# Scan units of the other half in rows 22 to 28, B and C tables used one to three rows sooner, and six weight casts issued earlier

## Chip, cores and metric

The kernel runs on the 8 cores of one Trainium2 chip. Each core works on 2048 positions of its own, and the metric is the time in microseconds (us) of the slowest core, as the median of several executions. Times inside the program are counted in us from the first instruction of the profiled execution, on its slowest core, core 4, unless another core is named.

## The reference, cut to what matters

One decoder layer has two branches on the same normalised input: sliding-window attention, and an S5 state space model (a diagonal complex recurrence over positions). A gated sum, an output projection and an FFN follow. The change is in the S5 branch and in the casts of the weights:

```
u = (rms_norm(x) @ w_in)[..., o3:o4]                 # 512 channels
lb_re, lb_im, bb_re, bb_im = s5_discretize(lam_re, lam_im, log_dt, b_re, b_im)
bu = einsum('gph,btgh->btgp', bb, ug)                # what each position adds to the state
h[t] = lb * h[t-1] + bu[t]                           # associative scan over positions
y = Re(C h) + D u;  z = gelu(y);  out = z * sigmoid(z @ w_glu + b_glu)
```

A sequence of 4096 positions is shared by two cores. Each core first runs the state alone over the other half's 2048 positions (only the state at their end is used), and then over its own half, where it needs the outputs as well.

## The kernel before, in words

The program has two blocks. The first computes the S5 branch, and the second (the main stage) does attention, merge and FFN for four tiles of 512 positions. No engine starts the second block before all have left the first.

The first block takes 34 rows x = 0 to 33. A row is a load of 128 positions: 0 to 15 are the other half, 16 gives the keys and values before the own half, 17 to 32 are the own half, and 33 is the 16 sample tokens. A list `order`, built at the start, gives the order of the steps for PE and ACT and the PSUM banks:

- `T` x+1: eight transposes of a row on PE (L950), two copies out on ACT (L796; in rows 16 to 22 the second is on DVE, L497), and then ACT's square sum (L787, which waits for the row's load) and root (L789) of row x+3 after `T` x.
- `U` x: the projection of row x on PE (L959). ACT writes it out scaled (L812, L807 for row 33). For the scale it needs the reciprocal of the root, which DVE takes in `root_inverse` (L485).
- `uTp`, `uTo`: transposes of the finished rows, of the other half and of the own one (PE L967, ACT L819). `uTo` 4 to 7 need all rows to 32.
- `B` q (q = 0 to 3): transposes of the table that `b_part(q)` computes on POOL (PE L978, ACT L825). `K` q: matmuls with the table of `c_part(q)` (PE L990, L992), with two ACT copies of the table ahead (`wd_out`, L831) and one behind (`k_out`, L836). `b_part` and `c_part` are six POOL operations of 128x1024 or 128x1088 each (L1141). Their buffers are single: `b_part(q)` waits after two operations for `B` q-1, and `c_part(q)` waits after one for `K` q-1 and its copies.
- `V` part, q: 32 matmuls (L1006) that give DVE the inputs of `scan_unit(part, q)`. Part 0 is the other half and part 1 the own.

A scan unit on DVE is four products with one input in PSUM (L612 to L615), two sums (L620, L621), eight scans (L635, L636) and six small operations (L648 to L654). In part 1 there are six more large ones for the output. Since an engine takes its instructions in order, the reciprocals that rows still need are put between: `scan_unit(0, 0, 25, 26)` takes those of rows 25 and 26 at two pauses within the unit (behind the four products, and after four of the eight scans). `Y` q (L1031 to L1037) needs unit (1, q) and the table `TT`: SP writes `kd` (after the fourth `k_out`), waits for it, and reads it back in eight loads (L414) behind row 33. The `Z` and `G` steps follow (L1061, L1070) and end with DVE L709.

POOL also issues the weight casts, which read float32 `wst` and write bf16 `wcast`, 512 KB written in each of them (`cast`, L1130). The main stage's SP loads tiles of `wcast` from there. Casts 0 to 13 go out in pairs behind the B and C parts. POOL then waits for `TT`, issues five loads for the main stage (L1195, L1196), and casts 14 to 19 behind them. Casts 20 to 49 belong to the main stage; its first ones follow its own loads, and the others are paced.

## Time and profile before

| what | value |
|---|---|
| time, median of 3 runs | 1254.49 us (1251.96 to 1255.64) |
| span of the profiled execution, slowest core | 1257.1 us (cores: 1240.4 to 1257.1) |
| the profiled execution's own time beside its span | none is listed apart; the span is 2.6 us over the median |
| PE, DVE, ACT, POOL busy over the span | 82%, 53%, 42%, 19% |
| granted TensorE clock, median of each die | 0.921 and 0.920 |
| first block | until 299.24 us |
| main stage | from 299.24 us to the end |

The shares are averages over the two blocks. PE is the busiest engine of the main stage, but not of the first block. So the first block has to be read by itself, from the timeline and the list of waits. A wait shown in brackets is idle time of that engine just before the instruction, with what ended it.

### The profile page before, as it was taken

The numbers are of one execution on the slowest core, as the hardware profiler recorded it, in microseconds if no ns is written. First come the engines' busy times: TensorE is split into PE (matmuls) and PEld (weight loads), VectorE is DVE, ScalarE is ACT, GpSimd is POOL, SyncE is SP. The second block draws the span as 40 slices with busy tenths as digits, with TensorE's granted clock in tenths as the row PEclk, the third lists the DMA queues.
The fourth block names the chain that finished last, engine by engine and source line by source line (L and its number), as shares of the span: only waits on it lengthen the run. The fifth ranks groups of instructions, "written<-read, shape, count | busy, mean of one in ns | idle before, by whom it ended". The sixth has DMA issues, their size and how long they took to land.

```text
span 1257.1 us, 21375 instructions; the slowest of 8 cores (1240.4 to 1257.1 us)
## 1 busy us (share of the span) xinstructions
PE 1027.6 (82%) x6399; PEld 565.6 (45%) x6486; DVE 668.0 (53%) x1308; ACT 522.8 (42%) x1099; POOL 235.1 (19%) x199
## 2 busy tenths in 40 slices
PE   2877665193758759999999999999999989789995
PEld 1445433162323325444445444444544458368842
DVE  4894278984334335564555565456555454334433
ACT  4877653085454226441445453063644133222202
POOL 0577385001033010311010121010021101000000
PEclk9898896596757879999999999999999999889998
DMA  8567814998937997994695346484343348134322
GB/s 242 146 130 147 151 36 74 107 179 181 152 68 174 161 178 199 177 183 171 187 272 145 105 134 173 157 244 144 123 131 121 122 164 254 51 118 152 128 92 69
DMA packets 56590, 186.67 MB, mean 148 GB/s; under 512 B 12160, under 2 KB 18464, under 8 KB 55296
## 3 DMA queue, kind: packets, MB, share of 16 engines
q1 hardware_dynamic: 43008, 128.88, 34.8%
q0 software_dynamic: 13472, 56.42, 25.5%
q8 instruction: 57, 0.93, 0.3%
q14 instruction: 53, 0.43, 0.1%
HBM read 204.85 MB, written 37.03 MB: 192 GB/s over the span
## 4 chain that ended last, share of the span: by engine, by line
PE 51%; DVE 8%; ACT 6%; issue 5%; DMA 3%; POOL 2%; DVEq 0%; ACTq 0%; POOLq 0%; SPq 0%
PE ps L2156 15%; PE ps L2117 11%; PE ps L2188 10%; PE ps L2134 4%; PE vv L2000 4%; DMA arena<-wcast 3%; DVE arena L1579 3%; ACT arena L1860 2%; PE ps L2172 2%; POOL arena L1445 2%; DVE arena L1590 1%; ACT arena L1949 1%; PE ps L1990 1%; PE ps L2095 1%; PE vv L2085 1%
## 5 line engine op out<-in xcount | busy, mean ns | idle before, releaser
L2156 PE MATMUL ps<-arena 128*128 128x512 bf16 (+1 forms) x1730 | 313.0, 340 | 2.3 <-ACT arena L1910 0.7
L2156 PEld LDWEIGHTS ps<-arena 128*128 128x128 bf16 x1760 | 170.7, 98 | 132.1 <-issue 4.6
L2117 PE MATMUL ps<-arena 128*128 128x512 bf16 (+1 forms) x792 | 149.6, 345 | 14.7 <-DMA arena<-wcast 6.9
L2188 PE MATMUL ps<-arena 128*128 128x512 bf16 (+1 forms) x626 | 138.1, 379 | 0.6
L1935 ACT ACTIVATE arena<-ps 128x512 f32<-128x512 f32 (+1 forms) x110 | 56.6, 514 | 168.8 <-PE ps L2156 156.8
L1445 POOL TENSOR_TENSOR arena<-arena 128x1024 bf16<-128x1024 f32 x32 | 60.4, 1891 | 308.3 <-DVE arena L1592 308.3
L2117 PEld LDWEIGHTS ps<-arena 128*128 128x128 bf16 x800 | 79.1, 100 | 79.9 <-issue 20.7
L1722 DVE SCALAR_TENSOR_TENSOR arena<-ps,arena 128x512 f32<-128x512 f32 (+1 forms) x92 | 63.6, 691 | 92.7 <-PE ps L2188 73.5
L1694 DVE SCALAR_TENSOR_TENSOR arena<-arena,ps 128x512 f32<-128x512 f32 (+1 forms) x110 | 64.3, 585 | 84.9 <-ACT arena L1935 82.8
L1698 DVE TENSOR_TENSOR arena<-ps,arena 128x512 bf16<-128x512 f32 (+1 forms) x110 | 64.7, 588 | 63.0 <-PE ps L2156 55.0
L2188 PEld LDWEIGHTS ps<-arena 128*128 128x128 bf16 (+1 forms) x638 | 61.7, 97 | 76.3 <-issue 2.1
L2134 PE MATMUL ps<-arena 128*128 128x512 bf16 (+1 forms) x264 | 67.5, 410 | 20.2 <-DMA arena<-wcast 12.5
L1949 ACT ACTIVATE arena<-arena 128x1024 bf16<-128x1024 f32 (+1 forms) x17 | 17.9, 1054 | 154.2 <-DVE arena L1722 153.3
L1502 POOL DMA_DIRECT2D y<-arena x16 | 8.5, 533 | 372.9 <-DVE arena L1733 372.9
L959 PE MATMUL ps<-arena 128*128 128x512 bf16 (+2 forms) x258 | 69.2, 412 | 6.4 <-ACT arena L812 5.7
L1860 ACT ACTIVATE arena<-vv,arena 128x256 f32<-128x256 f32 x128 | 58.9, 473 | 31.8 <-DVE arena L1584 20.6
L950 PE MATMUL ps<-identf,arena 128*128 128x128 f32 (+1 forms) x224 | 35.3, 304 | 44.4 <-DMA mg<-mask_g 20.3
L461 DVE TENSOR_TENSOR arena<-arena 128x16 f32<-128x16 f32 (+6 forms) x106 | 58.5, 552 | 18.2 <-ACT arena L882 7.7
L1642 DVE SCALAR_TENSOR_TENSOR arena<-arena,ps 128x512 f32<-128x512 f32 (+1 forms) x40 | 23.4, 584 | 83.1 <-PE ps L2117 39.8
L1141 POOL TENSOR_TENSOR arena<-arena 128x1024 f32<-128x1024 f32 x24 | 55.1, 2295 | 57.6 <-DVE arena L461 36.0
L1673 DVE SCALAR_TENSOR_TENSOR arena<-ps,arena 128x512 f32<-128x512 f32 (+1 forms) x34 | 23.5, 690 | 56.8 <-PE ps L2134 56.8
L2134 PEld LDWEIGHTS ps<-arena 128*128 128x128 bf16 (+1 forms) x272 | 27.3, 104 | 55.5 <-issue 31.1
(247 smaller groups left out, 1498.1 us busy)
## 6 DMA issues: line engine op xcount, KB each, us to landing
arena<-wcast SPq DMA_DIRECT2D x192, 512.0 KB, 4.7
wcast<-wst POOLq DMA_DIRECT2D x48, 512.0 KB, 14.9
arena<-xo POOLq DMA_DIRECT2D x32, 512.0 KB, 10.8
y<-arena POOLq DMA_DIRECT2D x16, 512.0 KB, 4.6
arena<-xp SPq DMA_DIRECT2D x14, 512.0 KB, 4.8
arena<-xo SPq DMA_DIRECT2D x13, 512.0 KB, 8.2
arena<-w_u SPq DMA_DIRECT2D x1, 2048.0 KB, 13.9
arena<-kd SPq DMA_DIRECT2D x8, 256.0 KB, 12.7
```

Source lines behind the costliest of these rows:

```text
L461: e.tensor_tensor(out=o, in0=a, in1=b, op=how).then_inc(S[name], 1)
L959: ins = e.matmul(ps[0:rows, 0:n], lhsT=xnT[x % 2][:, kc, 0:rows], rhs=w[:, kc, :], start=(kc == 0), stop=(kc == 7))
L1445: e.tensor_tensor(out=Pb[:, sl, :], in0=Sx[:, sl, :], in1=dn[:, sl].unsqueeze(2).broadcast_to([128, 4, 256]), op=ALU.mult).then_inc(S["pn" ...
L1694: did(e.scalar_tensor_tensor(out=tg[:, 0:n], in0=th[k % 2][:, 0:n], scalar=1.0, in1=pg[:, 0:n], op0=ALU.add, op1=ALU.mult), "hT")
L1698: did(e.tensor_tensor(out=hT[:, ft, lc:lc + n], in0=pu[:, 0:n], in1=tg[:, 0:n], op=ALU.mult), "hT")
L1722: mk["down", ti, hf, fgp, j] = did(e.scalar_tensor_tensor(out=xv, in0=ps[0:rows, :], scalar=0.5, in1=xv, op0=ALU.mult, op1=ALU.add), "down")
L1860: e.activation(out=Sx[:, i, :], in_=ps[:, h, :], func=AF.Exp, scale=0.125, bias=ngm[:, i:i + 1], accum_out=dn[:, i:i + 1])
L1935: e.activation(out=th[k % 2][:, 0:n], in_=pg[:, 0:n], func=AF.Tanh, scale=0.5).then_inc(S["th"], 1)
L2117: ins = e.matmul(ps[:, 0:n], lhsT=w[:, kc, dc], rhs=x[:, kc, c0:c0 + n], start=(kc == 0), stop=(kc == nk - 1))
L2134: ins = e.matmul(ps[0:rows, :], lhsT=mergedT[:, kc, j * 128:j * 128 + rows], rhs=wo[hf][kc // 4][:, kc % 4, :], start=(kc == 0), stop=(kc ...
L2156: ins = e.matmul(ps[:, 0:n], lhsT=w[:, kc, ff * 128:(ff + 1) * 128], rhs=h2T[:, kc, lc:lc + n], start=(kc == 0), stop=(kc == 7))
L2188: ins = e.matmul(ps[0:rows, :], lhsT=hT[:, fgp * 8 + kc, j * 128:j * 128 + rows], rhs=wd[kc // 4][:, kc % 4, :], start=(kc == 0), stop=(kc ...
```

## The change

Three tables set the steps now. `B` comes in rows 8, 12, 15 and 19 (before 9, 13, 17 and 21). `V` of part 0 comes in rows 22, 24, 26 and 28 (before 24, 27, 30 and 33). `K` comes in rows 23, 26, 29 and 32 (before 26, 29, 32, and the last one after `V` 1, 0). On DVE the four units of part 0 stand directly one behind the other, with reciprocals of two rows within each. On POOL the casts behind the four C parts are 2, 4, 6 and 2 (before 2, 2, 2 and 2), and none is left behind the loads for the main stage.

```
+        B_AT = (8, 12, 15, 19)
+        V_AT = (22, 24, 26, 28)
+        K_AT = (23, 26, 29, 32)
...
-            if x in (24, 27, 30, 33):
-                order.append(("V", 0, (24, 27, 30, 33).index(x)))
+            if x in V_AT:
+                order.append(("V", 0, V_AT.index(x)))
...
-        order += [("V", 1, 0), ("K", 3), ("V", 1, 1), ("V", 1, 2), ("V", 1, 3)]
+        order += [("V", 1, 0), ("V", 1, 1), ("V", 1, 2), ("V", 1, 3)]
...
             root_inverse(24)
             scan_unit(0, 0, 25, 26)
-            root_inverse(27)
-            scan_unit(0, 1, 28, 29)
-            root_inverse(30)
-            scan_unit(0, 2, 31, 32)
+            scan_unit(0, 1, 27, 28)
+            scan_unit(0, 2, 29, 30)
+            scan_unit(0, 3, 31, 32)
             root_inverse(33)
-            scan_unit(0, 3)
             scan_unit(1, 0)
...
             for q in range(4):
                 c_part(q)
-                cast(e, 2 * q + 6); cast(e, 2 * q + 7)
+                for n in ((6, 7), (8, 9, 10, 11), (12, 13, 14, 15, 16, 17), (18, 19))[q]:
+                    cast(e, n)
...
             e.dma_start(out=wqk, in_=w_qkv).then_inc(S["wqk_in"], 16)
-            for n in range(14, 20):
-                cast(e, n)
```

In the changed file the same lines of the first block stand one to three further down (L950 is L951, L1006 is L1007, L485 is L488).

PE from row 22 on, before: the first row is `U` 22, L1093 is the turn of row 16's keys, and the L1006 is `V` 0, 0, which stands behind `U` 24.

```order
L959 MATMUL ps<-arena 128x512 x8
L950 MATMUL ps<-identf,g1t 128x128 x8
L959 MATMUL ps<-arena 128x512 x8
L1093 MATMUL vv<-identb,arena 128x128
L950 MATMUL ps<-identf,arena 128x128 x8
L959 MATMUL ps<-arena 128x512 x8
L1006 MATMUL vv<-arena 64x128 x32
L950 MATMUL ps<-identf,arena 128x128 x8
L959 MATMUL ps<-arena 128x512 x8
L967 MATMUL ps<-identb,arena 128x128 x8
```

The same place now, again from `U` 22: L1007 is `V`, and L991 with L993 is `K` 0.

```order
L960 MATMUL ps<-arena 128x512 x8
L1007 MATMUL vv<-arena 64x128 x32
L951 MATMUL ps<-identf,g1t 128x128 x8
L960 MATMUL ps<-arena 128x512 x8
L1094 MATMUL vv<-identb,arena 128x128
L991 MATMUL ps<-ssm_mem,arena 32x256 x8
L993 MATMUL ps<-arena,identf 128x16
L951 MATMUL ps<-identf,arena 128x128 x8
L960 MATMUL ps<-arena 128x512 x8
L1007 MATMUL vv<-arena 64x128 x32
```

`V` 0, 0 has moved two rows up, `V` 0, 1 now stands behind `U` 24, and `K` 0 has moved from row 26 to row 23.

PE from row 33's projection (16 positions) to the end of the `V` steps, before: `V` 0, 3, the sample transposes, `uTo` 4 to 7, `V` 1, 0, `K` 3, and `V` 1, 1 to 1, 3.

```order
L990 MATMUL ps<-ssm_mem,arena 32x256 x8
L992 MATMUL ps<-arena,identf 128x16
L959 MATMUL ps<-arena 16x512 x8
L1006 MATMUL vv<-arena 64x128 x32
L1100 MATMUL ps<-identb,arena 128x16 x32
L967 MATMUL ps<-identb,arena 128x128 x32
L1006 MATMUL vv<-arena 64x128 x32
L990 MATMUL ps<-ssm_mem,arena 32x256 x8
L992 MATMUL ps<-arena,identf 128x16
L1006 MATMUL vv<-arena 64x128 x96
```

The same place now, where the first two rows are `K` 3 and no step of the other half is left behind row 33:

```order
L991 MATMUL ps<-ssm_mem,arena 32x256 x8
L993 MATMUL ps<-arena,identf 128x16
L960 MATMUL ps<-arena 16x512 x8
L1101 MATMUL ps<-identb,arena 128x16 x32
L968 MATMUL ps<-identb,arena 128x128 x32
L1007 MATMUL vv<-arena 64x128 x128
```

What moved is `V` 0, 3 (to row 28) and `K` 3 (to row 32).

POOL from the end of the last C part to the end of the block, before (L1130 are casts, L1183 is the load of w_glu, L1195 and L1196 are the loads for the main stage):

```order
L1141 TENSOR_TENSOR ssm_mem<-ssm_mem 128x1088
L1130 DMA wcast<-wst 16x16384 x2
L1183 DMA arena<-w_glu 128x2048
L1195 DMA arena<-xo 128x1x1024 x4
L1196 DMA arena<-w_qkv 128x6144
L1130 DMA wcast<-wst 16x16384 x6
```

POOL now, from the end of `c_part(2)` on:

```order
L1142 TENSOR_TENSOR ssm_mem<-ssm_mem 128x1088
L1131 DMA wcast<-wst 16x16384 x6
L1142 TENSOR_TENSOR ssm_mem<-arena 128x1088 x2
L1142 TENSOR_TENSOR ssm_mem<-ssm_mem 128x1088
L1142 TENSOR_TENSOR ssm_mem<-arena 128x1088 x2
L1142 TENSOR_TENSOR ssm_mem<-ssm_mem 128x1088
L1131 DMA wcast<-wst 16x16384 x2
L1185 DMA arena<-w_glu 128x2048
L1197 DMA arena<-xo 128x1x1024 x4
L1198 DMA arena<-w_qkv 128x6144
```

The group of six casts that stood last on POOL is gone. Six stand ahead of the last C part where two did, and four behind `c_part(1)`.

## Rows read from the trace of the kernel before

**Rows 1.** Timeline, from row 33 to the own half: start, duration, engine, line, operation, idle.

```profile
198.98 0.68 ACT L807 ACTIVATE arena<-ps,arena 16x512 bf16<-16x512 f32 x1 [2.13 <-PE ps L959]
...
206.75 1.92 PE L1006 MATMUL vv<-arena 128*64 128x128 bf16 x32 [1.26 <-ACT arena L819]
...
212.54 0.69 DVE L612 TENSOR_TENSOR arena<-vv,arena 128x512 f32<-128x512 f32 x1
```

**Rows 2.** Timeline of DVE where the first block ends, core 4.

```profile
290.73 0.23 DVE L709 TENSOR_TENSOR ssm_mem<-arena 128x64 bf16<-128x64 f32 x1 [0.64 <-ACT arena L937]
299.24 0.14 DVE L1737 MEMSET arena<- 128x24 f32 x3 [8.28 <-PEq L1200]
```

**Rows 3.** The same place on core 7.

```profile
293.39 0.14 DVE L1737 MEMSET arena<- 128x24 f32 x3 [2.44 <-PEq L1200]
```

**Rows 4.** Last state output, core 4 (line 425): timeline row, then issue to landing.

```profile
264.71 21.22 SPq L425 DMA_DIRECT2D sims<-arena  x1
...
DMA to landing us min/median/max: 34.6/34.6/34.6
```

**Rows 5.** Casts 14 to 19, core 4 (line 1130): timeline row, then issue to landing.

```profile
251.34 3.02 POOL L1130 DMA_DIRECT2D wcast<-wst  x6
...
DMA to landing us min/median/max: 25.2/36.6/44.0
```

**Rows 6.** Timeline: first instruction of units 0, 1 and 3, last of 0 and 1.

```profile
146.46 0.69 DVE L612 TENSOR_TENSOR arena<-vv,arena 128x512 f32<-128x512 f32 x1 [24.02 <-PE vv L1006]
...
153.82 0.16 DVE L654 TENSOR_TENSOR arena<-arena 128x4 f32<-128x4 f32 x1
...
159.81 0.69 DVE L612 TENSOR_TENSOR arena<-vv,arena 128x512 f32<-128x512 f32 x1 [5.76 <-PE vv L1006]
...
176.31 0.16 DVE L654 TENSOR_TENSOR arena<-arena 128x4 f32<-128x4 f32 x1
...
200.28 0.69 DVE L612 TENSOR_TENSOR arena<-vv,arena 128x512 f32<-128x512 f32 x1 [3.95 <-PE vv L1006]
```

**Rows 7.** Scans of unit 1 beside POOL's table work, in the timeline.

```profile
170.77 3.22 DVE L635 TENSOR_TENSOR_SCAN arena<-arena 128x128 f32<-128x128 f32 x1
...
171.55 2.15 POOL L1141 TENSOR_TENSOR ssm_mem<-arena 128x1088 f32<-128x1088 f32 x1
...
174.28 0.40 DVE L635 TENSOR_TENSOR_SCAN arena<-arena 128x128 f32<-128x128 f32 x1
```

**Rows 8.** POOL's start on the rest of `c_part(1)`, and the casts behind it.

```profile
158.10 2.14 POOL L1141 TENSOR_TENSOR ssm_mem<-arena 128x1088 f32<-128x1088 f32 x1 [19.97 <-ACT arena L831]
...
170.51 1.02 POOL L1130 DMA_DIRECT2D wcast<-wst  x2
```

**Rows 9.** Three places between rows 16 and 24, in the timeline.

```profile
99.26 1.09 PE L950 MATMUL ps<-identf,arena 128*128 128x128 f32 x4 [7.61 <-DVE arena L497]
...
127.23 1.68 PE L959 MATMUL ps<-arena 128*128 128x512 bf16 x7
...
137.43 1.06 ACT L787 ACTIVATE arena<-arena 128x1024 bf16<-128x1024 f32 x1 [6.46 <-DMA arena<-xo]
```

**Rows 10.** PE at `V` 0, 0 and at `K` 0, in the timeline.

```profile
145.13 1.08 PE L1006 MATMUL vv<-arena 128*64 128x128 bf16 x32
...
154.39 1.09 PE L990 MATMUL ps<-ssm_mem,arena 128*32 128x256 f32 x16
```

**Rows 11.** Stretches: PE, PEld, DVE, ACT, POOL busy; granted clock, DMA share, GB/s.

```profile
158.00:170.60 12.60, 8.17 (x82) 5.16 (x81) 10.52 (x9) 10.21 (x20) 11.93 (x6) 1.00 0.01 4
...
248.60:252.00 3.40, 3.37 (x23) 2.19 (x24) 3.23 (x6) 0.88 (x1) 3.23 (x7) 0.50 0.60 126
252.00:256.00 4.00, 3.76 (x40) 2.20 (x39) 3.88 (x12) 3.31 (x7) 2.36 (x5) 0.75 1.05 236
```

**Rows 12.** Issue to landing of the two casts issued from 189.69 on.

```profile
DMA to landing us min/median/max: 6.3/7.6/8.8
```

**Rows 13.** The way of `TT`: `kd` written, first user of `TT`.

```profile
212.45 0.38 SPq L408 DMA_DIRECT2D kd<-arena  x1
...
248.63 0.37 PE L1031 MATMUL ps<-arena 128*128 128x256 bf16 x1 [19.45 <-DMA arena<-kd]
```

**Rows 14.** POOL in the main stage, at its paced casts.

```profile
425.44 1.93 POOL L1130 DMA_DIRECT2D wcast<-wst  x4 [33.67 <-DMA wcast<-wst]
```

More of the change, by code:

```diff
@@ L313, in build @@
                 order += [("uTp", 4 + 2 * (x - 17)), ("uTp", 5 + 2 * (x - 17))]
-            if x in (9, 13, 17, 21):
-                order.append(("B", (9, 13, 17, 21).index(x)))
-            if x in (24, 27, 30, 33):
-                order.append(("V", 0, (24, 27, 30, 33).index(x)))
+            if x in B_AT:
+                order.append(("B", B_AT.index(x)))
+            if x in V_AT:
+                order.append(("V", 0, V_AT.index(x)))
             if x == 23:
@@ L321, in build @@
                 order.append(("uTo", x - 25))
-            if x in (26, 29, 32):
-                order.append(("K", (26, 29, 32).index(x)))
+            if x in K_AT:
+                order.append(("K", K_AT.index(x)))
         order += [("usT", 0), ("uTo", 4), ("uTo", 5), ("uTo", 6), ("uTo", 7)]
-        order += [("V", 1, 0), ("K", 3), ("V", 1, 1), ("V", 1, 2), ("V", 1, 3)]
+        order += [("V", 1, 0), ("V", 1, 1), ("V", 1, 2), ("V", 1, 3)]
         order += [("Y", 0), ("Y", 1), ("Vs", 0), ("Y", 2), ("Y", 3), ("Ys", 0)]
```

## The prediction

> **What bounds the kernel now.** The change lies in the first block, so I read that block by itself: first the timeline at both of its ends, then the list of waits, then stretches for the clock and the DMA share.
>
> At the end of the row stage the timeline shows DVE as the path. Row 33 is written out by 199.66, and the own half's first inputs (`V` 1, 0) are ready at 208.67, but the first own unit starts at 212.54, right behind unit (0, 3), which began at 200.28 [rows 1, 6]. From there four own units and the gated part behind them run to 290.96, 78.4 us later [rows 1, 2]. PE and ACT mostly wait in this tail.
>
> The row stage ahead of it is bound by DVE too, in an indirect way. Unit 0 takes 7.5 us (146.46 to 153.98), unit 1 16.7 us (159.81 to 176.47) and unit 3 12.3 us (200.28 to 212.54), for the same instructions [rows 1, 6]. The difference is POOL. A scan that takes 0.40 us alone takes 3.22 beside a table operation of POOL, and ends when that one has ended [rows 7]. The reciprocals of later rows are queued inside these slow units, so ACT, PE and then the next row wait for them. DVE has long holes as well: 24.02 us before unit 0, 5.76 before unit 1, 3.95 before unit 3 [rows 6].
>
> The last place is the border of the blocks. DVE's last instruction ends at 290.96, and the next block starts at 299.24, 8.3 us later [rows 2]. The last state output lands at 264.71 + 34.6 = 299.3 [rows 4], and the last of casts 14 to 19, issued at about 253.8, at 253.8 + 44.0 = 297.8 [rows 5]. On core 7 the same hole is 2.44 us [rows 3]. So I read the border as a wait for transfers to land, not as a fixed price.
>
> **The change, step by step.**
>
> *B steps.* The same 16 transposes and four copies each, only earlier. `B` 2 in row 15 falls into a hole where PE waited 7.61 us for DVE [rows 9], where before it stood in row 17, with nothing beside it. DVE's work under POOL's B parts stays the same. I take 5 us less at row 22 (its projection at 122 in place of 127.23 [rows 9]). The bounds are 0, if POOL or the row loads set the pace there, and 8, the hole of 7.61 filled. The load that ACT waits for until 137.43 was issued behind a row's transposes, so it moves with the rows [rows 9].
>
> *V steps.* Unit 0 now starts at about 125, inside the hole of 24.02 us, and costs nothing. `V` 0, 1 stands where `V` 0, 0 stood (145.13 [rows 10]), 5 us sooner: unit 1 starts at 140.
>
> *C parts.* `c_part(1)` waited for `K` 0 and its copies until 158.10, and then took 12.4 us, to 170.5 [rows 8]. `K` 0 was run at 154.39 [rows 10], 3.7 us ahead. Now it stands in row 23, behind ACT's wait of 137.43 less 5, at about 134, and the part goes from 137 to 150. From part to part there are 12.4 us of work, 3.7 us from `K` to the start, and up to 1 us of cast issues. So the parts end at about 150, 167 and 184.
>
> *Units 1 to 3.* From 140 on DVE has no holes: 3 x 7.5 = 22.5 us, and the price of three C parts. A part cost 9.2 us where it ran under unit 1 (16.7 - 7.5), and 4.8 where it ran partly beside unit 3 (12.3 - 7.5). So three cost 14 to 28 us. I take 24, near the upper end, since all three now lie under units. DVE has finished the other half at 140 + 22.5 + 24 = 186.5, and row 33's reciprocal follows at once. Row 33 is out at 187.5 (before 199.66). From there to the end of `V` 1, 0 it was 9.0 us (199.66 to 208.67 [rows 1]), and this path is now bare: sample transposes, `uTo` 4 to 7, `V` 1, 0. The first own unit starts at 196.7 in place of 212.54: **15.8 us less**. Even with rows that don't move, it is 212.54 - 208.8 = 3.7 less. With the full 8 us of the first step and 22 in place of 24 it is 21 less.
>
> *K 3 and TT.* `K` 3 moves with the last part to about 186. From the write of `kd` to the first use of `TT` it took 36.2 us (212.45 to 248.63 [rows 13]), so `TT` comes at 222. `Y` 3 waits for the last own unit, about 47 us after the first one's start, at 244, and `Y` 0 to 2 want some 10 us before. `TT` has 10 us to spare, and costs nothing. Without that cover each us comes on top.
>
> *Casts.* Six DMA issues less at the end of POOL, and six more between the C parts, where POOL is not waited for by more than 2 us (0.5 us an issue [rows 5, 8]). The DMA share was 0.01 from 158 to 170.6 [rows 11]. A pair alone was in after 8.8 us [rows 12], so 4.4 us each. The eight casts from number 12 on take 35 us from 167, to 202. They lie beside the `kd` write for 15 us, which could move `TT` to 237 and cost up to 5.
>
> *Against the casts stands a rule.* The pair issued during unit 2 on DVE landed in 6.3 and 8.8 us, the quickest of all [rows 12], so I charge nothing for DVE's work beside them. The Trainium skill, page "SBUF — State Buffer", section "SBUF: two separate sides", says that a DMA issued from GpSimd can be starved of descriptors while VectorE runs an operation in a two-port mode, such as a float32 copy within SBUF. By that rule the casts would hang on DVE's units, and the sum would be that of the slow rival below; by the row it stays as it is.
>
> *Clock.* When PE starts on `Y` 0 after its long wait, it runs at 0.50 for 3.4 us and at 0.75 for 4 (1.2 GHz and then partly 2.4 GHz), which loses 3.4 x 0.5 + 4 x 0.25 = 2.7 us [rows 11]. That lay beside the own units. Now `Y` 0 to 2 run early, PE is idle again until the last unit, and the cold start falls on `Y` 3 and `Z`: **2.7 us more** (0 to 5).
>
> *Border.* The six casts no longer stand beside the state outputs, and the main stage's loads start some 20 us sooner. I take core 7's 2.44 us: **5.8 us less** (0 to 5.8).
>
> *Main stage.* Nothing in it is changed. Its weights are late where POOL waits 33.67 us for its own paced casts [rows 14]. Those are issued relative to the main stage's start, so this moves along and gives nothing.
>
> **Sum.** -15.8 + 2.7 - 5.8 = -18.9 us. The profiled execution goes from 1257.1 to 1238.2, and since it lay 2.6 over the median of 1254.49, the median goes to 1235.6: I say **1236**.
>
> **The rivals.**
>
> - *Rows don't gain.* Nothing is won before row 22, since loads or POOL set the pace: unit 1 starts at 146.5, and the own half 6.5 us later than in my sum. -9.3 + 2.7 - 5.8 gives 1242. For it: ACT waited 6.46 us for a load, and casts now stand closer to loads. Against it: the holes on PE and DVE.
> - *The border is a fixed price.* Then 5.8 fall away: 1241. For it: the row names PE's branch as what ended the hole, not a transfer [rows 2]. Against it: 299.24 and 299.3 agree, and core 7 has 2.44.
> - *More than that.* The B steps give 8 and the contention is milder (21 in all), and the clock costs 1: 1254.5 - 21 - 5.8 + 1 = 1229.
> - *Taken back.* The main stage, held by its casts and weights, starts sooner but ends as before: 1254. Against it: its casts follow its own start.
> - *Slower: `TT` comes late.* If casts go at the pace of the last six, 44.0 / 6 = 7.3 us each, the eight from number 12 on hold the DMA engines from 167 to 225. `kd` and `TT` need 36 us behind them: 261. From `TT` to the end of the block it was 42.3 us (248.63 to 290.96), so the block's work ends at 303, 12.4 later than before, and with the border's 5.8 the median is 1261. It decides from `TT` landing after 254.4 (248.63 + 5.8). Against it: those six had five loads in front of them and small ones beside them, and the pair alone took 8.8.
>
> **How the numbers follow.** About 0.3% (4 us) is what a measurement of this kernel can tell from no change. Chances: my sum 0.42; rows don't gain 0.21; border fixed 0.12; more 0.13; taken back 0.06; slower 0.06. Faster is the first four, 0.88; same 0.06; slower 0.06. The range goes from 1226, a little under the best case, to 1248, where the rows give the least (-3.7 + 2.7 - 5.8 = -6.8 makes 1247.7). It leaves out the last two cases and a part of the outer ones.
>
> **What would show it.** In the changed profile: unit 0's first product at 122 to 130; no hole over 2 us on DVE between unit 1's start and the last of part 0; row 33 written out near 188; the first own unit at 194 to 203; `TT` in before 240; granted clock near 0.5 at `Y` 3; the hole before the second block's first DVE instruction under 4 us; the main stage as long as before. The prediction is wrong if DVE's other half still ends after 200, if PE waits for `kd` in `Y` 3's place, or if the second block still starts more than 6 us behind DVE's last instruction.

## The result and the profile after

The changed kernel took 1249.38 us (median of 6 runs, 1247.63 to 1252.70) beside 1253.77 us of the kernel before on the same chip. The ratio is 0.9962, with a 95% interval of 0.9946 to 0.9978: faster by 0.4%. The forecast was 1236 us with a range of 1226 to 1248, so the direction was right and the time lies 1.4 us outside the range. The profiled execution has a span of 1251.1 us on core 4, again the slowest, where it was 1257.1.

Lines of the changed kernel are numbered 1 to 3 higher than those of before: a unit's first product is line 615 (was 612), `V`'s product 1007 (was 1006).

The timeline of DVE of the kernel after, core 4: start, duration, engine, line, operation, idle time in front of it and what ended it. The first four rows are the other half's units; then come row 33's reciprocal, the first own unit, the last instruction of the first block and the first of the second. They answer to [rows 1, 2, 6].

```profile
133.50 0.69 DVE L615 TENSOR_TENSOR arena<-vv,arena 128x512 f32<-128x512 f32 x1 [4.60 <-PE vv L1007]
147.81 0.69 DVE L615 TENSOR_TENSOR arena<-vv,arena 128x512 f32<-128x512 f32 x1 [6.80 <-PE vv L1007]
172.13 0.68 DVE L615 TENSOR_TENSOR arena<-vv,arena 128x512 f32<-128x512 f32 x1
182.35 0.69 DVE L615 TENSOR_TENSOR arena<-vv,arena 128x512 f32<-128x512 f32 x1
200.10 0.14 DVE L488 RECIPROCAL arena<-arena 16x1 f32<-16x1 f32 x1
213.82 0.69 DVE L615 TENSOR_TENSOR arena<-vv,arena 128x512 f32<-128x512 f32 x1 [13.58 <-PE vv L1007]
...
293.46 0.23 DVE L712 TENSOR_TENSOR ssm_mem<-arena 128x64 bf16<-128x64 f32 x1 [0.64 <-ACT arena L938]
294.05 0.14 DVE L1737 MEMSET arena<- 128x24 f32 x3 [0.37 <-PEq L1200]
```

The other half's units end at 200.1, where the forecast had 186.5. Unit 0 starts 13 us sooner than in [rows 6], and all of it is gone by the first own unit, which starts at 213.82 in place of 212.54 [rows 1]. The time was gained at the border of the blocks: the idle time in front of the second block is 0.37 us, on this core (8.28 before [rows 2]) and on the seven others (2.44 to 7.64 before). The balance on core 4 is +1.3 (first own unit), +1.5 (from there to the end of the block, 79.9 us in place of 78.4), -7.9 (border) and -0.8 (the rest of the kernel), which makes the 6.0 us between the spans.

Where the 13 us went is seen on the engines that feed DVE. The timelines of PE, POOL and ACT of the kernel after, core 4, in order of time:

```profile
174.97 1.92 PE L1007 MATMUL vv<-arena 128*64 128x128 bf16 x32 [7.75 <-DVE arena L618]
184.98 2.13 POOL L1142 TENSOR_TENSOR ssm_mem<-arena 128x1088 f32<-128x1088 f32 x1 [7.82 <-ACT arena L832]
197.57 1.96 PE L991 MATMUL ps<-ssm_mem,arena 128*32 128x256 f32 x16 [6.51 <-POOL ssm_mem L1142]
198.22 0.69 ACT L813 ACTIVATE arena<-ps,arena 128x512 bf16<-128x512 f32 x1 [8.47 <-DVE arena L488]
200.00 3.58 PE L960 MATMUL ps<-arena 128*16 128x512 bf16 x8
203.79 0.68 ACT L808 ACTIVATE arena<-ps,arena 16x512 bf16<-16x512 f32 x1 [2.71 <-PE ps L960]
211.72 3.52 PE L1007 MATMUL vv<-arena 128*64 128x128 bf16 x62 [1.27 <-ACT arena L820]
```

- Row 1: `V` 0, 3, now in row 28, waits 7.75 us. It writes the one pair of banks that the other half's inputs share, so it has to wait until DVE has read `V` 0, 2, and DVE is still in unit 1. Row 29 is queued behind it on PE, and the last C part waits for a step further down this queue (row 2).
- Rows 3 and 5: `K` 3 stands in row 32 and waits 6.51 us for the last C part. The projection of row 33 stands behind it and starts at 200.00.
- Row 4: ACT waits 8.47 us for a reciprocal that is queued inside the slow units on DVE.
- Rows 6 and 7: so row 33 is written out at 203.79 + 0.68 = 204.5 (199.66 before), and `V` 1, 0 starts at 211.72.

Unit 1 alone took 24.3 us (147.81 to 172.13). Four rows of DVE's timeline from inside it:

```profile
155.40 3.67 DVE L638 TENSOR_TENSOR_SCAN arena<-arena 128x128 f32<-128x128 f32 x1 [0.17 <-DVE arena L624]
160.31 2.30 DVE L639 TENSOR_TENSOR_SCAN arena<-arena 128x128 f32<-128x128 f32 x1
167.62 1.91 DVE L651 TENSOR_TENSOR arena<-arena 128x4 f32<-128x4 f32 x1
169.85 2.28 DVE L656 TENSOR_TENSOR arena<-arena 128x4 f32<-128x4 f32 x1
```

The scans are those of [rows 7]. New is that an operation on 128x4, 0.16 us (the mean of its kind in the own half's units), takes 1.9 to 2.3 us too. The Trainium skill, page "SBUF — State Buffer", section "Who interferes with whom", says that a VectorE instruction with two SBUF inputs contends with a GpSimd instruction that reads SBUF, and that this contention is an exclusive lock. These rows agree: the small operation waits as long as a scan does.

### The profile page after: what moved, and what is told of

It is laid out like the page before. It is cut to its first block, busy times and chain, and to the rows that moved or that the text cites. A ratio compares the mean times of both kernels' runs of the same rounds, so it can differ in the third digit from the quotient of the medians.

```text
span 1251.1 us, 21462 instructions; the slowest of 8 cores (1236.3 to 1251.1 us)
## 1 busy us (share of the span) xinstructions
PE 1039.4 (83%) x6486; PEld 571.9 (46%) x6486; DVE 675.7 (54%) x1308; ACT 523.5 (42%) x1099; POOL 231.0 (18%) x199
## 4 chain that ended last, share of the span: by engine, by line
PE 52%; DVE 8%; ACT 5%; issue 5%; DMA 3%; POOL 2%; DVEq 0%; ACTq 0%; POOLq 0%; SPq 0%
PE ps L2156 15%; PE ps L2117 11%; PE ps L2188 10%; PE ps L2134 5%; PE vv L2000 4%; DMA arena<-wcast 3%; DVE arena L1579 3%; ACT arena L1860 2%; PE ps L2172 2%; POOL arena L1445 2%; DVE arena L1590 1%; ACT arena L1949 1%; PE ps L1990 1%; PE vv L2019 1%; PE ps L2095 1%
## 5 line engine op out<-in xcount | busy, mean ns | idle before, releaser
L2156 PE MATMUL ps<-arena 128*128 128x512 bf16 (+1 forms) x1760 | 316.5, 340 | 0.7 <-ACT arena L1910 0.7
L2117 PE MATMUL ps<-arena 128*128 128x512 bf16 (+1 forms) x800 | 151.8, 347 | 14.3 <-DMA arena<-wcast 7.6
L2188 PE MATMUL ps<-arena 128*128 128x512 bf16 (+1 forms) x638 | 138.9, 379 | 0.0
L2134 PE MATMUL ps<-arena 128*128 128x512 bf16 (+1 forms) x272 | 68.4, 410 | 19.3 <-DMA arena<-wcast 12.6
L960 PE MATMUL ps<-arena 128*128 128x512 bf16 (+2 forms) x272 | 72.2, 414 | 0.0
L951 PE MATMUL ps<-identf,arena 128*128 128x128 f32 (+1 forms) x224 | 36.0, 310 | 36.6 <-DMA mg<-mask_g 19.0
L1142 POOL TENSOR_TENSOR arena<-arena 128x1024 f32<-128x1024 f32 x24 | 52.0, 2166 | 57.2 <-DVE arena L464 34.8
## 6 DMA issues: line engine op xcount, KB each, us to landing
wcast<-wst POOLq DMA_DIRECT2D x48, 512.0 KB, 15.8
```

The lines of the kernel that those rows point to most:

```text
L960: ins = e.matmul(ps[0:rows, 0:n], lhsT=xnT[x % 2][:, kc, 0:rows], rhs=w[:, kc, :], start=(kc == 0), stop=(kc == 7))
L2117: ins = e.matmul(ps[:, 0:n], lhsT=w[:, kc, dc], rhs=x[:, kc, c0:c0 + n], start=(kc == 0), stop=(kc == nk - 1))
L2134: ins = e.matmul(ps[0:rows, :], lhsT=mergedT[:, kc, j * 128:j * 128 + rows], rhs=wo[hf][kc // 4][:, kc % 4, :], start=(kc == 0), stop=(kc ...
L2156: ins = e.matmul(ps[:, 0:n], lhsT=w[:, kc, ff * 128:(ff + 1) * 128], rhs=h2T[:, kc, lc:lc + n], start=(kc == 0), stop=(kc == 7))
L2188: ins = e.matmul(ps[0:rows, :], lhsT=hT[:, fgp * 8 + kc, j * 128:j * 128 + rows], rhs=wd[kc // 4][:, kc % 4, :], start=(kc == 0), stop=(kc ...
```

## The experiments

Twelve kernels were run, each beside the kernel before on the same chip. The table has the ratio to the kernel before with its 95% interval, and means over the eight cores of one profiled execution, in us. The cores of one execution differ by several us in these times (the first own unit of the kernel after lies between 207.7 and 213.8), so a difference of 1 or 2 us between two means is weak evidence. The columns: start of unit 0 and of the first own unit; the time at which POOL's wait for `kd` and its eight loads into `TT` ends (`TT` in); the end of the first block on DVE and the start of the second; and the landing time of the `kd` write. "a" is the kernel after.

```
kernel                        ratio [95%]              unit 0  own unit  TT in   end    2nd blk  kd write
before                        1                        145.0   211.2    246.4   290.1   296.7    12.9
after                         0.9962 [0.9946, 0.9978]  131.3   212.2    239.5   292.2   292.5    17.3
before, casts of a            1.0016 [1.0000, 1.0032]  143.3   214.6    254.5   297.1   297.4    14.6
a, casts of before            0.9956 [0.9928, 0.9984]  131.0   208.8    226.4   290.9   291.2     5.3
a, banks                      0.9949 [0.9930, 0.9968]  130.3   210.4    237.6   290.5   290.9    16.3
a, banks, reciprocals         0.9924 [0.9894, 0.9953]  131.2   206.7    240.8   285.8   286.2    23.4
 the same, casts of before    0.9902 [0.9875, 0.9928]  131.8   203.0    224.0   283.5   283.9    10.6
  the same, K 3 of before     0.9879 [0.9852, 0.9906]  131.4   197.3    226.9   278.7   280.8     4.8
   the same, 3 casts early    0.9874 [0.9845, 0.9903]  130.9   197.0    236.5   279.4   279.7    14.4
   the same, B of before      0.9889 [0.9862, 0.9916]  130.1   199.6    228.1   282.0   282.4     3.8
a, casts and K 3 of before    0.9931 [0.9907, 0.9956]  131.3   206.1    233.5   287.2   287.6     2.8
a, B of before                0.9966 [0.9952, 0.9981]  129.9   211.6    244.0   291.4   291.8    21.6
a, small C parts              1.0088 [1.0059, 1.0117]  131.7   220.1    241.1   300.3   300.6     8.0
 the same, casts of before    0.9836 [0.9803, 0.9869]  131.1   195.8    216.1   277.0   277.3     7.9
```

The theory after the result was that the border's gain comes from the six casts, as forecast, and that the row stage lost its gain to POOL's contention, to the bank pair, to the place of the reciprocals and to `K` 3. The rival was that the order is worth nothing at all and only the casts count.

### The two halves of the change apart

The casts alone, put into the kernel before:

```diff
-                cast(e, 2 * q + 6); cast(e, 2 * q + 7)
+                for n in ((6, 7), (8, 9, 10, 11), (12, 13, 14, 15, 16, 17), (18, 19))[q]:
+                    cast(e, n)
...
-            for n in range(14, 20):
-                cast(e, n)
```

> The kernel before with the casts alone moved: 2, 4, 6 and 2 behind the four C parts, none behind the main stage's loads. Theory A (the border of the blocks waited for the six late casts and the state outputs landing, and this is all of the change's gain): the hole before the second block's first DVE instruction falls from 8.3 to about 0.4 us, the row stage stays as before, and the time falls by 6 to 8 us, ratio about 0.994 to 0.995, so more than the whole change gave. Rival B (the earlier casts delay the row loads, and so ate the gain of the new order): the first own unit starts several us after 212.5, and the ratio is 0.998 or more.

It came out at 1.0016, no gain at all, although the hole at the border is gone. The timeline of POOL on core 3, first of the kernel before, then of this one, shows why: the idle time in the brackets is its wait for `kd` and `TT`.

```profile
248.44 2.09 POOL L1195 DMA_DIRECT2D arena<-xo  x4 [38.61 <-DMA arena<-kd]
...
251.01 3.01 POOL L1130 DMA_DIRECT2D wcast<-wst  x6
```

```profile
188.27 2.94 POOL L1130 DMA_DIRECT2D wcast<-wst  x6
...
257.63 2.09 POOL L1196 DMA_DIRECT2D arena<-xo  x4 [50.70 <-DMA arena<-kd]
```

`TT` is in 9.2 us later (257.63 against 248.44). Most of that is not the casts' own transfers: `kd` is written at 218.56 in place of 211.51, 7.1 us later (6.2 as a mean over the cores), and the way from there to `TT` is 2.1 us longer (2.0 as a mean). `kd` is late because the six issues shift POOL against unit 2: the last C part then runs beside the unit without a stop, and the unit takes 25.7 us in place of 15.9 (179.72 to 205.42, and 179.37 to 195.25 before). Row 33's reciprocal stands behind it, with `V` 1, 0 and `K` 3 behind row 33. On all eight cores the second block then starts 42.4 to 44.5 us after `TT` is in, which is the own half's `Y`, `Z` and gated work, and no longer 49.1 to 51.0 us as in the kernel before. Eight us less behind `TT`, eight us later `TT` (254.5 in place of 246.4): the two cancel. Theory A was right about the hole and wrong about the time; rival B was right about the ratio, and the first own unit came 3.5 us later as a mean, but not because row loads were waited for (4.1 us of ACT's waits for `xo` per core, 5.9 before).

The other half of the change, with the casts as before (the same diff, reversed, in the kernel after):

> The changed kernel with its casts put back as before (pairs behind the C parts, six behind the main stage's loads). Theory A: the row order alone gives nothing, the first own unit starts at about 213 as in the changed kernel, the border hole is back at 6 to 8 us, PE starts cold on Y 3, and the time is 1 to 4 us over the kernel before, ratio 1.001 to 1.003. Rival B: without the early casts the rows show their gain, the first own unit starts before 207, and the ratio is under 0.997.

It gave 0.9956, all of the change's gain, and the hole is closed here too (0.36 us on every core), with the six casts in their old place. The timeline of POOL and of DVE, core 4:

```profile
226.76 2.09 POOL L1196 DMA_DIRECT2D arena<-xo  x4 [30.53 <-DMA arena<-kd]
...
229.34 3.02 POOL L1131 DMA_DIRECT2D wcast<-wst  x6
```

```profile
204.55 0.69 DVE L615 TENSOR_TENSOR arena<-vv,arena 128x512 f32<-128x512 f32 x1 [12.06 <-PE vv L1007]
...
288.49 0.14 DVE L1738 MEMSET arena<- 128x24 f32 x3 [0.36 <-PEq L1201]
```

`TT` is in 20 us sooner on average than before (226.4 against 246.4), so by the 50 us that it took before from there to the second block, casts 14 to 19 and the state outputs would be in at 276.7, and DVE is done only at 290.9. The casts' share is seen in the DMA section of the profile, for the stretch from 140 to 212 us of core 4: kernel after, then this one (queue: packets, MB, share of 16 engines; issue: count, KB each, median us to landing).

```profile
q0 software_dynamic: 451, 6.67, 74.1%
...
wcast<-wst POOLq DMA_DIRECT2D x12, 512.0 KB, 14.7
...
kd<-arena SPq DMA_DIRECT2D x1, 368.0 KB, 16.9
```

```profile
q0 software_dynamic: 352, 3.67, 32.1%
...
wcast<-wst POOLq DMA_DIRECT2D x6, 512.0 KB, 7.6
...
kd<-arena SPq DMA_DIRECT2D x1, 368.0 KB, 9.4
```

Both theories fall in part: the order is worth the gain, and the moved casts are worth nothing or cost a little. They do slow `kd` on its way: with them it is written 2.8 us later as a mean (199.7 against 196.9), and `TT` is in 39.8 us after that in place of 29.6. The first own unit is 3.4 us later with them, but the times (0.9962 and 0.9956) cannot be told apart.

### What holds the row stage

Two pairs of banks in turn for the other half's inputs:

```diff
-                pr = 0 if step[1] == 0 else 2 * (step[2] % 2)
+                pr = 2 * (step[2] % 2)
```

> The changed kernel with the V steps of the other half on alternating pairs of PSUM banks (0, 1 and 2, 3) in place of 0, 1 for all. Theory C1 (PE's wait of 7.75 us for unit 2's products at the fourth V step, which holds row 29 and K 2, is what gave the gain back): K 2 runs at about 174 in place of 182, C part 3 ends some 7 us sooner, the first own unit starts at 206 or 207, ratio about 0.990 to 0.992. Theory C2 (the reciprocals inside the units hold the rows as well, since ACT waits in order for that of row 29, which DVE takes only after unit 2's products): PE's wait goes, but the same time is lost one step later, the first own unit stays at 212 to 214, and the ratio stays within 0.001 of the changed kernel's 0.996.

The first own unit comes 1.7 us sooner, where theory C1 had 5 to 6; the ratios 0.9949 and 0.9962 cannot be told apart. The bank pair was a small cost at most. In addition, three reciprocals in each unit:

```diff
-            scan_unit(0, 0, 25, 26)
-            scan_unit(0, 1, 27, 28)
-            scan_unit(0, 2, 29, 30)
-            scan_unit(0, 3, 31, 32)
-            root_inverse(33)
+            scan_unit(0, 0, 25, 26, 27)
+            scan_unit(0, 1, 28, 29, 30)
+            scan_unit(0, 2, 31, 32, 33)
+            scan_unit(0, 3)
```

> As the run with alternating banks, and the reciprocals taken sooner: three in each unit (rows 25 to 27, 28 to 30, 31 to 33), none in the fourth. Theory C (rows are locked to the units by banks and reciprocals together): rows run ahead of the units, K 2 starts when C part 2 is done at about 172, part 3 ends before 190, row 33 is out at about 190, and the first own unit starts at 199 to 203, when DVE's other half is done; ratio about 0.984 to 0.988. Rival D (only the port shared with POOL counts, DVE's other half ends at 200 whatever the rows do): the first own unit starts within 2 us after DVE's other half, so at 201 or 202 at best; the two are told apart by where DVE's other half ends, before 197 under C, at 200 or later under D.

Another 3.7 us, but the own unit (206.7) is not at the 199 to 203 of theory C. Nor is the ratio as low: it is 0.9924, and its interval overlaps with those of the kernel after and of the one with banks alone. The end of the other half, which was to tell C from D, is at 198.0 us as a mean, where the kernel after has 198.3 and the one with banks alone 197.4. So rival D was right that banks and reciprocals do not end the other half sooner. What they gain is that row 33 runs beside unit 3 and no longer behind it: the own unit comes 8.7 us after the other half in place of 13.8, though not within D's 2 us. It differs from core to core: the first own unit at 199.6 on core 3 and at 216 on cores 1 and 7. There ACT waited for rows of x, on core 7:

```profile
177.66 1.06 ACT L787 ACTIVATE arena<-arena 128x1024 bf16<-128x1024 f32 x1 [9.46 <-DMA arena<-xo]
```

That load shares the DMA engines with the casts, which the next kernel puts back (the diff of the first experiment, reversed):

> The kernel with alternating bank pairs and three reciprocals behind each unit (its first own unit at 206.68 us as a mean over the cores, but 216 on cores 1 and 7, where the x loads were waited for 17.7 us), and in it the casts put back where they stood before the change: two behind each C part and six behind the loads that wait for kd. Theory A (the moved casts only fill the DMA queues: the kd write took 17 to 26 us to land with them and 4 to 9 us without): x loads are waited for under 8 us on every core, kd lands within 10 us, first own unit at 204 us or earlier as a mean and none above 209, the hole between the blocks stays under 1 us, time ratio to the kernel before 0.987 to 0.991. Theory B (the six casts behind the kd loads make the hole at the border, as I forecast): the hole is back with 4 us or more and the ratio is 0.994 or more.

Theory A held in its main points: own unit at 203.0, no core above 207.7, hole 0.36, ratio 0.9902 (its interval overlaps with that of 0.9924). It missed in two: on core 7 x was still waited for 10.1 us in sum (17.6 with the casts moved), and the `kd` write took up to 14.0 us. Then `K` 3 back behind `V` 1, 0:

```diff
-        K_AT = (23, 26, 29, 32)
+        K_AT = (23, 26, 29)
...
-        order += [("V", 1, 0), ("V", 1, 1), ("V", 1, 2), ("V", 1, 3)]
+        order += [("V", 1, 0), ("K", 3), ("V", 1, 1), ("V", 1, 2), ("V", 1, 3)]
```

> The kernel above (casts as before the change) with K 3 put back behind V 1,0 instead of row 32, so that row 33's projections and V 1,0 no longer stand behind the last C part. Theory A (K 3 in row 32 holds row 33 for about 5 us where the last C part is late, and nothing needs kd that early): the wait on the last C part stands behind V 1,0, first own unit 2 to 6 us earlier than in the kernel above on the cores where K 3 was waited for; kd is written 5 to 10 us later; hole still under 2 us; ratio lower than the kernel above by 0.001 to 0.004. Theory B (kd's time is what sets the end of the first block and the border): the hole comes back with 3 us or more and the ratio is as the kernel above or worse.

The first own unit starts at 197.3 us as a mean, 5.7 us sooner, and the ratio is 0.9879. That overlaps with 0.9902, but lies clear of the 0.9962 of the kernel after. Its timeline on core 4, where row 33's reciprocal and the last unit of the other half stand in front of the first own unit:

```profile
186.56 0.14 DVE L488 RECIPROCAL arena<-arena 16x1 f32<-16x1 f32 x1
186.64 0.66 DVE L615 TENSOR_TENSOR arena<-vv,arena 128x512 f32<-128x512 f32 x1
197.29 0.69 DVE L615 TENSOR_TENSOR arena<-vv,arena 128x512 f32<-128x512 f32 x1 [3.09 <-PE vv L1006]
```

On cores 0 and 2 the hole at the border came back (5.53 and 8.87 us). DVE of core 2:

```profile
274.13 0.23 DVE L712 TENSOR_TENSOR ssm_mem<-arena 128x64 bf16<-128x64 f32 x1 [0.64 <-ACT arena L937]
283.23 0.14 DVE L1737 MEMSET arena<- 128x24 f32 x3 [8.87 <-PEq L1200]
```

What the border waits for can be read to a tenth of a us. SP's last transfer of the first block is the state output (`sims`); on the same core, its timeline row and its issue to landing:

```profile
247.58 21.69 SPq L428 DMA_DIRECT2D sims<-arena  x1
...
DMA to landing us min/median/max: 35.6/35.6/35.6
```

It lands at 247.58 + 35.6 = 283.2, and the second block starts at 283.23; on core 0 both are at 280.4. In the kernel before the two agree within 0.15 us on all eight cores, as [rows 2, 4] have them on core 4. On every core without the hole, in all kernels, this output lands before DVE's last instruction ends or within 0.2 us of it. It takes 30.5 to 35.4 us in the kernel before and 8.4 to 12.5 with the casts alone moved: the six casts make the hole by way of this one output.

`TT` was in at 231.19 on this core, and the second block starts 52.0 us later; on core 0 it is 50.7. With the 49.1 to 51.0 of the kernel before, the border with six casts behind `TT` comes about 50 us after `TT`, or at DVE's own end, whichever is later. The hole is back on these two cores since their DVE ends 9 to 11 us sooner than with `K` 3 in row 32, and `TT` is in 1.1 and 3.8 us later. `K` 3 back in the kernel with the casts of before and the change's banks and reciprocals:

> The order of the change without its casts, and K 3 behind V 1,0 as before the change (bank pairs and reciprocals as in the change). If K 3 in row 32 holds row 33 behind the last C part here too: first own unit 2 to 6 us earlier than 208.75, hole of 1 to 6 us on some cores, ratio 0.992 to 0.995. If the reciprocals and banks cover it: first own unit within 1.5 us of 208.75, hole back on most cores since kd is later, ratio 0.996 to 0.999.

The own unit comes 2.7 us sooner (206.1 against 208.8), the hole stays shut since DVE ends at 287.2 and `TT` plus 50 is 283.5. The ratio of 0.9931 is lower, within both intervals.

### Casts, B steps and contention priced

Three of the six late casts ahead of the wait for `kd`, in the fastest kernel so far (banks, reciprocals, casts and `K` 3 of before):

```diff
             e.dma_start(out=wglu_t, in_=w_glu).then_inc(S["wglu_in"], 16)
+            for n in range(14, 17):
+                cast(e, n)
...
-            for n in range(14, 20):
+            for n in range(17, 20):
```

> The fastest kernel so far (banks, three reciprocals behind each unit, casts as before, K 3 behind V 1,0; 1240.2 us; hole between the blocks 5.5 and 8.9 us on two cores) with three of the six late casts issued ahead of the wait for kd, behind the load of w_glu, at about 191 us, where the DMA queues are idle once the x loads are in. Theory A (late casts make the hole only where the kd loads come late; three casts land in 12 us, before kd is written): hole under 1 us on every core, kd lands no more than 3 us later, first own unit as before, ratio lower by 0.001 to 0.003 (0.985 to 0.987). Theory B (any cast ahead of kd delays it by its own length): kd 8 us or more later, Y waits, end of the first block 2 us or more later, ratio as before or higher.

The hole is gone on all cores, but `TT` is in 9.6 us later (236.5), as theory B had it, and cores 0, 2, 3 and 6 end their block 4 to 10 us later than in that kernel (the others 4 to 9 us earlier or within 1 us). The ratio is the same (0.9874 against 0.9879).

The B steps put back, `B_AT = (9, 13, 17, 21)`, first in the kernel after and then in the fastest one:

> The changed kernel with the B tables used in rows 9, 13, 17 and 21 as before the change. Theory A (B steps one to two rows sooner are worth about 5 us at row 22, as forecast): unit 0 of the other half starts at 134 to 138 us on average instead of 131.3, the first own unit comes 0 to 3 us later because later waits swallow the rest, ratio to the kernel before 0.996 to 0.999. Theory B (they are worth nothing, since phasor operations under POOL and the waits in rows 10 and 15 cost what they save): unit 0 at 130 to 132.5 us, first own unit and ratio as the changed kernel within 0.15% (0.9950 to 0.9975).

> The same fastest kernel with the B tables used in rows 9, 13, 17 and 21. In the changed kernel this put unit 0 1.4 us earlier (129.90 against 131.32) and left the time as it was. If B steps sooner are worth nothing here either: first own unit within 1.5 us of 197.3, ratio 0.986 to 0.990. If they were hidden before by later waits that are gone now: first own unit 2 to 5 us later, ratio 0.990 to 0.993.

In both, unit 0 starts 1.3 to 1.4 us *sooner* with the old steps, and the times cannot be told apart (0.9966 and 0.9962; 0.9889 and 0.9879). B steps sooner are worth nothing at unit 0. In the fastest kernel the own unit is 2.3 us later with the old steps, which is the second reading of the expectation, while the ratio is the first one's: whether sooner B steps are worth 2 us there stays open.

Last, POOL's contention with DVE, with C parts 1 to 3 cut to 1 of 17 columns (the rest of their tables is left uncomputed):

```diff
+                L = 17 if q == 0 else 1
...
-                c_r = crel[:, 4 * q:4 * q + 4, :].unsqueeze(2).broadcast_to([128, 4, 17, 16])
+                c_r = crel[:, 4 * q:4 * q + 4, :].unsqueeze(2).broadcast_to([128, 4, L, 16])
```

> The changed kernel with C parts 1 to 3 computed over 1 of their 17 columns per group (each POOL product 64 columns instead of 1088; the rest of these C tables is left as it stands in memory, so part of the state path is not computed); every instruction and wait stays. Theory A (units of the other half run at half speed because each DVE operation waits out a POOL operation on the shared port): units 0 to 3 follow one another in 13 to 15 us each instead of 14 to 24, the other half ends at 185 us or earlier (200 now), first own unit at 203 us or earlier on average (212.15 now), ratio to the kernel before 0.985 to 0.991. Theory B (the units are late because of V's banks, the rows' own chain and x loads, whatever POOL does): first own unit stays within 4 us of 212, ratio 0.993 to 0.998.

It was slower than the kernel before, 1.0088, and neither theory had that. The units did run freely, but the row stage stopped. DVE's units and the two long waits of ACT on core 4:

```profile
147.82 0.69 DVE L615 TENSOR_TENSOR arena<-vv,arena 128x512 f32<-128x512 f32 x1 [8.58 <-PE vv L1007]
156.62 0.69 DVE L615 TENSOR_TENSOR arena<-vv,arena 128x512 f32<-128x512 f32 x1 [1.16 <-PE vv L1007]
189.21 0.69 DVE L615 TENSOR_TENSOR arena<-vv,arena 128x512 f32<-128x512 f32 x1 [24.06 <-PE vv L1007]
```

```profile
180.55 1.06 ACT L788 ACTIVATE arena<-arena 128x1024 bf16<-128x1024 f32 x1 [19.30 <-DMA arena<-xo]
198.50 1.06 ACT L788 ACTIVATE arena<-arena 128x1024 bf16<-128x1024 f32 x1 [11.97 <-DMA arena<-xo]
```

Unit 1 took 8.8 us in place of 24.3. But short C parts no longer space the casts: 12 were issued between 132 and 166, and the three x loads behind them took 31.6 us to land (median) in place of 4.5. With the casts as before the change:

> The kernel with small C parts (C parts 1 to 3 over 1 of their 17 columns, the rest of these tables left as it stands, so part of the state path is not computed), with the casts put back as before the change: two behind each C part, six behind the loads that wait for kd. With the casts as changed it took 1266.16 us: units 1 and 2 took 13 and 11 us on average, but twelve casts were issued in a burst and an x load was waited for 19.3 us. Theory A (port contention in the units is real, and the casts' transfers hold up the x loads): x waits fall under 12 us in sum, first own unit 190 to 205 us instead of 220.05, ratio to the kernel before 0.980 to 0.990. Theory B (units and rows are bound by something else and the 1266 comes from the small C parts themselves): first own unit stays above 210 us and the ratio above 0.995.

Theory A held: x was waited for 7.4 us per core in place of 30.6, the first own unit starts at 195.8, and the ratio is 0.9836. Against the same kernel with full C parts (208.8) POOL's table work costs the first own unit 13 us, contention and late C parts together. The other half ends at 176.5 as a mean, with full C parts at 195.9: this is the only kernel in which it ends before 190.

## Why the prediction missed

*What failed: the row stage's 15.8 us less.* Measured: 1.3 us more on core 4, 1.0 more as a mean. The other half did not end at 186.5 but at 200.1, and the first own unit came 13.7 us behind that in place of 10.2. By the forecast's own steps on core 4, the 17.1 us between 196.7 and 213.82 are 7.8 for unit 1's start (147.81 in place of 140), 5.8 for units 1 to 3 and 3.5 for what stands behind them:

- **B steps.** Forecast 5 us less at row 22 and unit 0 at 125. Row 22's projection started at 130.34 in place of 127.23, 3.1 us *later* (1.4 as a mean: 128.2 and 126.7), and unit 0 at 133.50. With the old steps in the kernel after, row 22 is back at 126.8. The forecast let `B` 2 fall into PE's hole of 7.61 us, but there its table is not ready, and PE waits for POOL, 2.2 to 2.6 us on every core. Core 4:

```profile
98.23 3.55 PE L979 MATMUL ps<-identf,arena 128*128 128x128 f32 x16 [2.44 <-POOL arena L1142]
```

- **Units 1 to 3.** Forecast 22.5 + 24 = 46.5 us from unit 1's start to the end of the other half, measured 52.3 (147.81 to 200.1). So the contention term is 29.8 in place of 24, over its own upper bound of 28. Unit 1 alone paid 16.8 us, as most of two C parts lay beside it.
- **C parts.** Forecast to end at about 150, 167 and 184; they ended at 154.6, 172.1 and 197.4. The last one is 13 us late, mostly because `V` 0, 3 needs the bank pair that a slow unit holds, and `K` 2 stands behind it: a wait that the forecast leaves out. Banks and reciprocals together brought 5.5 us back at the first own unit.
- **K 3.** Costed at nothing, with 10 us to spare for `TT`. I looked only at `kd` behind it, and not at row 33 and `V` 1, 0, which are queued behind it on PE while it waits for the last C part. Row 33 was written out 4.4 us behind the end of the other half in place of 1.0. Moving `K` 3 back was worth 2.7 and 5.7 us at the first own unit, in two kernels.
- **Casts.** "Costs nothing" missed 3.4 us of the first own unit (212.2 against 208.8 without them), though the time did not show it. `TT` was in at 240.96 on core 4, just beyond the forecast's bound of 237; but `kd` was written at 201.2 where the forecast had 186, and that is 15 of the 19 us over its 222. It still cost nothing, since the own units end later. And POOL was already waited for by more than the 2 us that this step grants: in the kernel before, core 4, at `K` 2:

```profile
189.89 1.96 PE L990 MATMUL ps<-ssm_mem,arena 128*32 128x256 f32 x16 [4.62 <-POOL ssm_mem L1141]
```

With banks, reciprocals, casts and `K` 3 mended, the first own unit starts at 197.3, where the forecast had 196.7. That this agrees is luck: the forecast gets there by an other half that ends at 186.5 with row 33's path bare behind it, and in that kernel the other half ends at 194.8 as a mean, with row 33's path beside its last unit. Of the 14.9 us by which the own unit moved (212.2 to 197.3), 3.5 come from the other half's end and 11.4 from the path behind it. What kept the other half from 186.5 is mostly POOL's table work: only with small C parts and the casts of before did it end sooner, at 176.5.

*The starvation rule.* The Trainium skill, page "SBUF — State Buffer", section "SBUF: two separate sides", says that DMA issues from GpSimd can be starved by VectorE's two-port work, such as a float32 copy. The other half's units are products, sums and scans, without a copy, so the forecast stretched the rule when it hung the casts on them; whether any of these operations is a two-port one no run shows. What the runs show is another way for casts to cost: on core 4, from 140 to 212 us, a cast landed in 7.6 us (median) with six of them and in 14.7 with twelve, and the `kd` write was late with them. Whether descriptors were also late is not shown by any run.

*The clock.* Forecast +2.7, measured +1.5 on core 4. The cold start does fall on `Y` 3, after PE has waited 9.41 us for the last unit; stretches of core 4, kernel after (busy us of PE, PEld, DVE, ACT, POOL, then the granted clock, DMA share, GB/s):

```profile
257.00:261.50 4.50, 0.00 (x0) 0.00 (x0) 4.13 (x11) 0.00 (x0) 0.00 (x0) 0.50 0.96 221
261.50:265.50 4.00, 3.72 (x28) 2.37 (x30) 3.34 (x11) 1.08 (x2) 0.00 (x0) 0.54 0.28 67
265.50:269.50 4.00, 4.00 (x120) 3.61 (x116) 0.69 (x2) 2.69 (x6) 0.00 (x0) 1.00 0.12 37
```

At 0.54, mostly 1.2 GHz, for 4 us it loses (1 - 0.54) x 4 = 1.8 us: only one of the two slow stretches that [rows 11] had.

*The border.* Forecast -5.8, measured -7.9 on core 4, the term under-sized by 2.1. What the hole is was read rightly, in the first of its two sums: the last state output has to land. But I put its end down to the casts' new place. The order alone closes it, since it brings `kd` forward, and the casts alone close it and give the same time back through a later `kd`. The rival "`TT` comes late" has the right arithmetic for that second case (`TT` at 254.5, and 42.4 to 44.5 us from there to the second block, for which the forecast had taken 42.3 to the end), but not its cause: most of the delay is `kd` written late, not casts that hold the DMA engines.

*Main stage.* Unchanged, as forecast (957.05 against 957.86 us on core 4).

Of the rivals, "rows don't gain" (1242) had the right stage, but 7 us too little: it left untouched what was to be won between row 22 and the first own unit, which is where it was lost. "Taken back" (1254) was nearer in time, but its cause, a main stage that ends as before, did not happen.

## What to carry to other kernels

When a step is moved ahead in an in-order queue, price what stands behind it and what it waits for in its new place: here `K` 3 in front of row 33, `V` 0, 3 in front of row 29 and `B` 2 in front of its own table took a part of what the move had won. And where two engines hold each other up, a price taken from one overlap (here 9.2 us for a C part) need not hold when all overlap: three parts cost 29.8. A transfer that nobody waits for still has a price if it shares the DMA engines with one that somebody does. And where a hole is the later of two times (here: DVE's own end, and the landing of the last output, about 50 us from `TT`), moving either closes it, so gains there don't add up.

## What the runs showed that was not expected

- Less work on POOL made the kernel slower: cutting three C parts to a seventeenth cost 1.3% against the kernel after (1.0088 against 0.9962), since the casts that they spaced went out in a burst. POOL's arithmetic was the pacing of the casts. With fewer casts between them the same cut was worth 1.2% against the same kernel with full parts (0.9836 against 0.9956).
- An operation of DVE on 128x4 elements takes 0.16 us alone and 1.9 to 2.3 us beside POOL's table work, as long as a short one of the scans there.
- How casts delay a load: in the kernel with small C parts, core 4, from 140 to 212 us, the casts' queue had 354 packets for 63.0% of the 16 engines' time, that is 0.630 x 72 x 16 / 354 = 2.05 us of an engine for each, and the other loads' queue 608 packets for 12.5%, 0.24 us each. A load of x is 512 KB, 128 rows of 4 KB, 8 for each engine. The Trainium skill, page "DMA: Bandwidth & Descriptors", section "Queues, rings and completion order", says that a DMA engine takes turns between its queues packet by packet. If each row is a packet and one packet of a cast goes between any two, an estimate from these rows is 8 x (2.05 + 0.24) = 18 us for a load beside casts. The run has 31.6 (median of three), so taking turns explains a part at most, and the rest stays open. With the same casts spaced by full C parts, in the kernel after, it was 4.5 (median of three).
- The end of a block waits for a state output that nothing in it reads: on the ten cores that show a hole of over 2 us there (eight in the kernel before, two in the one with `K` 3 put back), the output's landing and the next block's first instruction agree within 0.15 us.
